# Two halves of ScalarE's and VectorE's work a chunk apart, y in a bank of its own, squares added on GpSimd, and the first feed-forward chunks in two parts, in an eight-core hybrid decoder layer

## The chip, the cores and the metric

The kernel runs on the 8 cores of one Trainium2 chip, two dies of four. There are no collectives: each core computes its own rows with all the weights. The metric is the device time in microseconds of the slowest core; the profile is that of the slowest core too, here core 6. Values are float32 throughout.

## The reference

One layer of a decoder, on a prompt of 1024 tokens and on 8 sequences of 8 new tokens, with D = 1024:

```
h  = rmsnorm(x);  u = h @ w_in                       # q, k, v (3 groups), z, x/B/C, dt, gates
A  = dilated sliding-window attention of 3 groups of 8 heads, merged
xBC = silu(causal depthwise conv of width 4);  dt = softplus(...)
y  = SSD scan of 32 heads, 4 B/C groups, state 128;  y = y + d_skip * x
y  = group_rmsnorm(y * silu(z))                      # 4 groups of 512 channels
m  = (sigmoid(ga) * (A @ w_attn_out) + sigmoid(gb) * (y @ w_ssd_out)) @ w_out
x1 = x + rmsnorm(m) * w1
f  = (silu(h2 @ w_up[:, :2816]) * (h2 @ w_up[:, 2816:])) @ w_down,  h2 = rmsnorm(x1) * w2
out = x1 + rmsnorm(f) * w3
```

Outputs are the layer's rows, the new key/value, conv and state caches.

## The kernel before

Each core computes 128 prompt rows and the 8 rows of one sample sequence (NO = 136 columns) of the output; keys, conv and states it computes over all 1032 tokens it can see. Activations have channels on partitions and tokens on columns. A weight **unit** is 128 x 1024 floats, 512 KB, streamed by SP's queue through 9 buffers `wraw`. A **chunk** is the result of one unit (two for the SSD projection) over one range of tokens in one PSUM bank. `CHUNKS` is the order of the 200-odd chunks: four groups of B (3 chunks), C (2), and four times x (3 chunks) and z (1); then gates, keys, queries, the three projections `b`, `a`, `o`, and the feed-forward `u`, `v` (gate and up, alternating) and `d`. The chunks of B, C, x and the keys are computed as three products of rounded halves: `wH` is a cast of ScalarE's (`high_part`), `wL` the rest, subtracted on GpSimd (`low_part`). z, gates and all later chunks are plain float32 matmuls, each two rows in the profile.

The order of everything else is written out as a list. `AFTER[q]` holds the steps behind chunk q; every engine goes through the same list `STEPS` in order, and its block has a function for the kinds that concern it (a table from kind to function at the end of each block). Within a step an engine waits on counters (semaphores), so whatever stands behind a waiting step in an engine's list waits with it.

The state-space part of a pair of heads p, whose z chunk is at place Z (x's three chunks are Z-3 to Z-1, the next pair's x chunks Z+1 to Z+3):

- ScalarE copies each x chunk into `craw`; at Z-1 `conv`: ScalarE writes the first tap into `cacc` (L1188), VectorE adds three (L1411).
- Z: `silu`, ScalarE on `cacc` (L1203, ends with `conv_done`), and a copy of its own rows, `xo`; `w1`: ScalarE exponentials `ce`, `etot` (L1222), VectorE differences `dr` (L1436).
- Z+1: `w2`: ScalarE exponential of `dr`, VectorE products of `ce` and `dr`.
- Z+2: `t`: TensorE transposes x (L824, L825) into X[0], X[1] and the front of X[2]; VectorE weights it into `xte`, `xdt` (L1459).
- Z+4: `s`: TensorE computes the state (L861), ScalarE copies it, VectorE finishes it (`sfin`); `zsilu`: silu of z.
- Z+5: `y`: TensorE (L876 to L884) into X[2] behind the transposed tail; VectorE adds the skip (`ypre`, L1490, ends with `y_ev`) and gates; ScalarE squares into `ysq`.
- Z+7, last pair of a group: `g`: TensorE adds the four `ysq` over partitions with a matrix of ones (L890), ScalarE square root, VectorE reciprocal (L1498) and four products `yt` (L1503).
- `tb` does for B and C what `t` does for x. For the last pair (p = 15) t, s, y come one chunk later.

For the group boundary the list of before reads (chunk 28 is the last of the first x of group 1, 29 its z):

```
25 C: conv 7, y 3 | 26 x: silu 7, cown 1 | 27 x: tb 1, g 0 | 28 x: conv 8 | 29 z: silu 8, w1 4 | 30 x: w2 4 | 31 x: t 4 | 33 z: s 4
```

In the out-projection each `mo` tile is squared (ScalarE) and summed by one matmul with ones (`os`, `sum_tile`, L1023). `n1`: root and reciprocal of the norm into `rsc`; VectorE and GpSimd make the input of the feed-forward, fpre = mo12 * rsc + xw2, in four parts (L1668, L1670; L693, L695), then VectorE x1 and ScalarE its squares. Chunk u0 starts when the first part is there. `n2`, behind v0: eight sums of x1's squares (L890), root and reciprocal `rs2`. The results of u0, v0, u1 are taken together (`TAKES`), since they need `rs2`. A chunk's PSUM bank is one of three.

Of the kernel before, what the change touches and what calls it, by code (L numbers as in the profile page):

```python
# [26 lines left out]
P = 128  # L27
# [141 lines left out]
_u0 = next(q for q, c in enumerate(CHUNKS) if c[0] == "u")  # L169
TAKES[_u0], TAKES[_u0 + 1], TAKES[_u0 + 2] = [], [], [_u0, _u0 + 1, _u0 + 2]  # L170
# [66 lines left out]
for _q in range(NC):  # L237
    for _kind, _i in [c[:2] for c in CHUNKS[max(0, _q - 1):_q]]:
        if _kind in "CBx" and chunk_of(_kind, _i) == _q - 1:
            _at(_q, "silu", _i)  # L240
            if _kind == "C":
                _at(_q, "cown", _i // 6)
# [66 lines left out]
def trunk(nc, t):  # L309
    ctx = ExitStack()  # L310
    with ctx:
# [154 lines left out]
        so_out = [sem(f"so_out{i}") for i in range(2)]  # L466
        gs_mm, gs_sqrt, gs_rec, yn_done = sem("gs_mm"), sem("gs_sqrt"), sem("gs_rec"), sem("yn_done")
# [15 lines left out]
        fo3_done = sem("fo3_done")  # L483
# [32 lines left out]
        def bank(q):  # L516
            return U[q % UB][:, 0:CHUNKS[q][4] - CHUNKS[q][3]]
# [139 lines left out]
        @block.gpsimd  # L657
        def _(pool):
            def low_hidden(c):

                for i, s in enumerate((slice(KD // 2, H_POOL), slice(0, KD // 2))):
                    pool.wait_ge(hH_done, 2 * c + i + 1)
                    pool.tensor_tensor(hL[:, s, normed(c)], xloc[:, s, normed(c)], hH[:, s, normed(c)].bitcast(F32),
                                       ALU.subtract).then_inc(hL_pool, 1)

            pool.memset(craw[0][:, :], 0.0).then_inc(pads, 1)
            pool.memset(craw[1][:, :], 0.0).then_inc(pads, 1)
            pool.wait_ge(wdt_in, 16)
# [36 lines left out]
            for kind, *a in STEPS:  # L705
                {"chunk": step_chunk, "n1": step_n1, "n3": step_n3}.get(kind, lambda *_: None)(*a)
# [3 lines left out]
        def _(pe):  # L710
# [68 lines left out]

            def step_chunk(q):  # L780
                kind, idx, src, lo, hi, segs = CHUNKS[q]
                if q >= UB:
                    taken(pe, q - UB)
# [10 lines left out]
                for s, (u, b0, b1, k0) in enumerate(segs):  # L794
# [4 lines left out]
                    for b in range(b0, b1):  # L799
# [3 lines left out]
                        if kind == "u" and idx == 0 and k in [m[0] for m in FFN]:  # L803
                            i = [m[0] for m in FFN].index(k)
                            if i < FFN_DVE:
                                pe.wait_ge(added_dve, i + 1)
                            else:
                                pe.wait_ge(added_pool, i - FFN_DVE + 1)
# [3 lines left out]
                        if kind not in WIDE:  # L812
                            mm = pe.matmul(bank(q), wraw[u % RAW][:, b * P:(b + 1) * P], SRC[src][:, k, :], start=k == 0, stop=end)  # L813
# [13 lines left out]
            def step_tb(g):  # L827
# [4 lines left out]
                behind(y_ev, "y")  # L832
# [11 lines left out]
            def step_t(p):  # L844
                n = pair_tile(p)
                pe.wait_ge(conv_done, n + 1)
                behind(b_ev, "tb")
                behind(xt_ev, "t")
                behind(y_ev, "y")
                turn(cacc[n % 2], n).then_inc(x_tr, 1)  # L850
# [13 lines left out]
            def step_y(p):  # L864
# [5 lines left out]
                behind(xt_ev, "t")  # L870
                behind(b_ev, "tb")
                pe.wait_ge(s0_in[p % 2], 16 * (p // 2 + 1))
                half = [slice(64 * e, 64 * e + 64) for e in range(2)]
                for part, (c0, c1) in enumerate(((0, P), (P, NO))):
                    for e in range(2):
                        pe.matmul(X[2][half[e], P + c0:P + c1], sT[p % 2][:, part, half[e]], ce[p % 2][:, e, c0:c1], start=True, stop=False)  # L876
                    if part == 0:
                        for j in range(PRE):
                            for e in range(2):
                                pe.matmul(X[2][half[e], P + QT * j:2 * P], xdt[p % 2][:, j, half[e]], dr[p % 2][:, e, DOFF[j]:DOFF[j] + DW[j]],  # L880
                                          start=False, stop=j == PRE - 1)
                    else:
                        for e in range(2):
                            mm = pe.matmul(X[2][half[e], P + c0:P + c1], xdt[p % 2][0:DS, PRE, half[e]], dr[p % 2][0:DS, e, ND:DR],  # L884
# [166 lines left out]
        def _(act):  # L1051
# [274 lines left out]
            for kind, *a in STEPS:  # L1326
                {"own": step_own, "dtc": step_dtc, "dt1": step_dt1, "dt2": step_dt2, "chunk": step_chunk, "conv": step_conv, "zsilu": step_zsilu, "gsig": step_gsig, "silu": step_silu, "tb": step_tb,
                 "w1": step_w1, "w2": step_w2, "s": step_s, "y": step_y, "g": step_g, "qb": step_qb,
# [5 lines left out]
        def _(dve):  # L1334
# [150 lines left out]
            def step_y(p):  # L1485
# [4 lines left out]
                dve.scalar_tensor_tensor(out=y, in0=xo[p % 2][:, :], scalar=dskip[:, p:p + 1], in1=X[2][:, P:P + NO],  # L1490
# [92 lines left out]
            def take(q):  # L1583
# [33 lines left out]
                if kind in "ud":  # L1617
# [44 lines left out]
            def step_n1():  # L1662
# [166 lines left out]
```

## Time and profile before

| | |
|---|---|
| time, median of 3 (lowest, highest) | 827.3 us (826.81, 829.15) |
| the profiled execution: time, span of core 6 | 827.83 us, 825.6 us |
| spans of the 8 cores | 816.8 to 825.6 us |
| median span, granted TensorE clock, die 0 and die 1 | 821.9 us, 0.989; 822.6 us, 0.985 |
| busy: TensorE, VectorE, ScalarE, GpSimd | 784.6, 370.3, 322.8, 147.8 us |
| DMA | 127.45 MB, mean 154 GB/s |

A row of a timeline is: start (us from the span's start), duration, engine, line, operation, out<-in, shapes, count; in brackets the idle time before it and what ended it. Matmuls are pipelined and their ends are modelled.

### The profile page before, as it was taken

Reading aid. Unit: us, or ns where it says so; the run is one execution under the profiler, and the core shown is the slowest. Engines: PE = TensorE matmul, PEld = TensorE weight load, DVE = VectorE, ACT = ScalarE, POOL = GpSimd, SP = SyncE. Lnnn points to the kernel's source line nnn. Section 1 sums busy time; section 2 is a strip of 40 time slices with the busy share of each in tenths; the row PEclk is TensorE's granted clock in tenths of the full one; section 3 lists DMA queues with packets and bytes.
Section 4 is the critical chain, followed back from the end, with each engine's and each line's share of the span. In section 5 each row is a group of like instructions: output and inputs, shape, how many; then the busy total and the mean of one; then the engine's idle time right before and its main releaser. Section 6 shows DMA issues by size and latency. Waiting matters only on the chain. (4 is left out here: it accounts for less than half of the span.)

```text
span 825.6 us, 15198 instructions; the slowest of 8 cores (816.8 to 825.6 us)
## 1 busy us (share of the span) xinstructions
PE 784.6 (95%) x6323; PEld 754.7 (91%) x6323; DVE 370.3 (45%) x736; ACT 322.8 (39%) x626; POOL 147.8 (18%) x72
## 2 busy tenths in 40 slices
PE   2798999999999999999999999999999998999996
PEld 2488999999999999999999999999999997999996
DVE  1748487657666567665665100123341255111112
ACT  2547564555545474546545322454221312000100
POOL 1481121121211112121002243634100001000001
PEclk9898999999999999999999999999999998999998
DMA  7701323423432423221346322995678684888880
GB/s 201 242 30 52 117 77 128 127 79 135 146 129 55 150 64 91 79 77 52 86 108 173 109 77 67 303 292 192 182 238 261 215 286 147 271 281 291 281 254 28
DMA packets 46420, 127.45 MB, mean 154 GB/s; under 512 B 4736, under 2 KB 17824, under 8 KB 46240
## 3 DMA queue, kind: packets, MB, share of 16 engines
q1 hardware_dynamic: 45872, 125.32, 48.5%
q8 instruction: 51, 0.84, 0.4%
q10 hardware_dynamic: 480, 1.16, 0.4%
q14 instruction: 17, 0.14, 0.1%
HBM read 122.02 MB, written 11.16 MB: 161 GB/s over the span
## 5 line engine op out<-in xcount | busy, mean ns | idle before, releaser
L817 PE MATMUL ps<-hH,wH 128*128 128x344 f32 (+3 forms) x672 | 217.5, 324 | 0.0
L819 PE MATMUL ps<-hH,wL 128*128 128x344 f32 (+3 forms) x672 | 211.7, 315 | 0.0
L818 PE MATMUL ps<-hL,wH 128*128 128x344 f32 (+3 forms) x672 | 211.5, 315 | 0.0
L514 POOL TENSOR_TENSOR wL<-wraw,wH 128x1024 fp32r<-128x1024 f32 x48 | 117.7, 2452 | 410.0 <-ACT wH L508 410.0
L1411 DVE SCALAR_TENSOR_TENSOR cacc<-craw,par,cacc 128x1035 f32<-128x1035 f32 (+1 forms) x72 | 106.8, 1484 | 53.4 <-ACT cacc L1188 51.7
L817 PEld LDWEIGHTS ps<-hH,wH 128*128 128x128 f32 x672 | 126.9, 189 | 2.6
L818 PEld LDWEIGHTS ps<-hL,wH 128*128 128x128 f32 x672 | 126.9, 189 | 0.1
L819 PEld LDWEIGHTS ps<-hH,wL 128*128 128x128 f32 x672 | 126.8, 189 | 0.0
L813 PE MATMUL ps<-mixs,wraw 128*128 128x136 f32 x832 | 101.6, 284 | 3.6 <-DVE mixs L1670 3.5
L813 PEld LDWEIGHTS ps<-mixs,wraw 128*128 128x128 f32 x832 | 100.1, 194 | 4.4 <-issue 3.2
L813 PE MATMUL ps<-ownh,wraw 128*128 128x136 f32 x704 | 89.1, 281 | 0.0
L813 PEld LDWEIGHTS ps<-ownh,wraw 128*128 128x128 f32 x704 | 84.9, 190 | 1.9 <-issue 0.9
L1151 ACT COPY craw<-ps 128x344 f32<-128x344 f32 (+3 forms) x68 | 29.1, 428 | 69.5 <-PE ps L819 69.4
L508 ACT CAST wH<-wraw 128x1024 fp32r<-128x1024 f32 x48 | 50.0, 1043 | 0.0
L1625 DVE COPY qT<-ps 128x136 f32<-128x136 f32 x12 | 3.6, 300 | 88.0 <-PE ps L813 88.0
L813 PE MATMUL ps<-ut,wraw 128*128 128x136 f32 x352 | 41.9, 279 | 0.0
L813 PEld LDWEIGHTS ps<-ut,wraw 128*128 128x128 f32 x352 | 41.3, 190 | 0.0
L729 PE MATMUL ps<-sq,consts 128*128 128x172 f32 (+1 forms) x64 | 19.2, 469 | 19.3 <-ACT sq L1059 19.3
L1203 ACT ACTIVATE cacc<-cacc 128x1035 f32<-128x1035 f32 (+1 forms) x24 | 24.0, 999 | 33.7 <-DVE cacc L1411 33.6
L817 PE MATMUL ps<-oHL,wH 128*128 128x264 f32 x128 | 37.1, 290 | 0.0
L1436 DVE TENSOR_TENSOR dr<-dr,cl 128x256 f32<-128x256 f32 (+1 forms) x64 | 16.5, 320 | 45.2 <-ACT ce L1223 45.2
L818 PE MATMUL ps<-oHL,wH 128*128 128x264 f32 x128 | 36.3, 284 | 0.0
(268 smaller groups left out, 1048.3 us busy)
## 6 DMA issues: line engine op xcount, KB each, us to landing
wraw<-w_stream_dram SPq DMA_DIRECT2D x186, 512.0 KB, 4.5
dr<-cum_scr SPq DMA_DIRECT2D x16, 328.0 KB, 3.6
xloc<-x_loc_dram SPq DMA_DIRECT2D x2, 1376.0 KB, 19.5
vraw<-cache_dram SPq DMA_DIRECT2D x9, 256.0 KB, 10.2
kt<-keys_dram SPq DMA_DIRECT2D x4, 512.0 KB, 6.8
kvs_out<-cache_dram SPq DMA_DIRECT2D x2, 992.0 KB, 7.8
xloc<-x_loc_dram SPq DMA_DIRECT2D x2, 688.0 KB, 12.2
sT<-state_ssm_dram SPq DMA_DIRECT2D x16, 64.0 KB, 3.4
```

The source lines that it names most:

```text
L508: eng.copy(wH[i % SPL][:, :], wraw[u % RAW][:, :]).then_inc(w_hi, 1)
L514: eng.tensor_tensor(wL[u % RAW][:, :], wraw[u % RAW][:, :], wH[i % SPL][:, :].bitcast(F32), ALU.subtract).then_inc(w_lo, 1)
L729: mm = pe.matmul(X[c][:, 0:width(c)], ones, sq[half][:, k, 0:width(c)], start=half == 0 and k == 0, stop=half == 1 and k == KD // 2 - 1)
L813: mm = pe.matmul(bank(q), wraw[u % RAW][:, b * P:(b + 1) * P], SRC[src][:, k, :], start=k == 0, stop=end)
L817: pe.matmul(bank(q), wh, sH[:, k, lo:hi], start=k == 0, stop=False)
L818: pe.matmul(bank(q), wh, sL[:, k, lo:hi], start=False, stop=False)
L819: mm = pe.matmul(bank(q), wl, sH[:, k, lo:hi], start=False, stop=end)
L1151: ins = act.copy(row[:, CW - 1 + lo:CW - 1 + last], b[:, 0:last - lo])
L1203: act.activation(cacc[n % 2][:, lo:CO], cacc[n % 2][:, lo:CO], ACT.Silu).then_inc(conv_done, 1)
L1411: dve.scalar_tensor_tensor(out=acc[:, lo:CO], in0=row[:, lo + i:CO + i], scalar=convp[:, tt, i:i + 1], in1=acc[:, lo:CO], op0=ALU.mult, op ...
L1436: dve.tensor_tensor(part, part, cl[:, PRE + j, hs].unsqueeze(2).to_broadcast([P, 2, DW[j]]), ALU.subtract)
L1625: dve.tensor_copy(dst, bank(q)).then_inc(by_dve, 1)
```

## The change

The steps are split. `acc` is ScalarE's first tap, at Z-1 as before; `conv` now is VectorE's three taps, at Z; `silu` moves to Z+1. For C, taps follow `acc` in the same step. `w1a` and `w2a` are ScalarE's halves, at Z and Z+2; `w1` and `w2` VectorE's, at Z+1 and Z+3. `s` at Z+4 keeps TensorE's and ScalarE's part, VectorE's is `sf` at Z+5. The square of y, `yq`, moves to Z+6, `g` to Z+8. y goes to X[4], in the bank of the norm sums, and TensorE's `t` and `tb` no longer wait for `y_ev`. GpSimd adds the squares (`yq`, `os`), so that `g` is one matmul and the norm of `o` two. Ahead of u0, TensorE multiplies the first three units by `xw2` into three banks; then u0, v0, u1 are computed from `mo12`, and VectorE puts the parts together: (bank * rsc + X[i]) * rs2 (or * silu). x1 is computed ahead of fpre. Chunks from u0 on have four banks.

The list at the group boundary becomes:

```
25 C: silu 6, acc 7, conv 7, sf 3, y 3 | 26 x: silu 7, cown 1, yq 3 | 27 x: tb 1 | 28 x: acc 8, g 0 | 29 z: conv 8, w1a 4 | 30 x: silu 8, w1 4 | 31 x: w2a 4, t 4 | 32 x: acc 9, w2 4 | 33 z: s 4, conv 9
```

The diff, cut to its core:

```diff
-TAKES[_u0], TAKES[_u0 + 1], TAKES[_u0 + 2] = [], [], [_u0, _u0 + 1, _u0 + 2]
+Q_F = next(q for q, c in enumerate(CHUNKS) if c[0] == "u")
+SUMMED = 3
+for _q in range(SUMMED):
+    TAKES[Q_F + _q] = [Q_F + i for i in range(SUMMED)] if _q == SUMMED - 1 else []
...
-        _at(_q, "conv", _i)
+        _late = int(_kind != "C")
+        _at(_q, "acc", _i)
+        _at(_q + _late, "conv", _i)
+        _at(_q + 1 + _late, "silu", _i)
+        if _kind == "C":
+            _at(_q + 1, "cown", _i // 6)
...
-    _at(_z, "w1", _p)
-    _at(_z + 1, "w2", _p)
+    _at(_z, "w1a", _p)
+    _at(_z + 1, "w1", _p)
+    _at(_z + 2, "w2a", _p)
     _late = int(_p == PAIRS - 1)
     _at(_z + 2 + _late, "t", _p)
+    _at(_z + 3, "w2", _p)
     AFTER[_z + 4 + _late].insert(0, ("s", _p))
     _at(_z + 4, "zsilu", _p)
+    _at(_z + 5 + _late, "sf", _p)
     _at(_z + 5 + _late, "y", _p)
+    _at(_z + 6 + _late, "yq", _p)
...
-        _at(_z + 7, "g", _p // XT)
+        _at(_z + 8, "g", _p // XT)
...
         def bank(q):
-            return U[q % UB][:, 0:CHUNKS[q][4] - CHUNKS[q][3]]
+            b = U[q % UB] if q < Q_F else (U + X[3:4])[(q - Q_F) % (UB + 1)]
+            return b[:, 0:CHUNKS[q][4] - CHUNKS[q][3]]
...
+            def step_y(p):            # GpSimd, kind yq
+                g, m = divmod(p, XT)
+                if m:
+                    pool.wait_ge(ysq_done, p + 1)
+                    if m > 1:
+                        pool.wait_ge(ysq_sum, (XT - 1) * g + m - 1)
+                    pool.tensor_tensor(ysq[:, 0, :], ysq[:, 0, :], ysq[:, m, :], ALU.add).then_inc(ysq_sum, 1)
+            def step_os(m):           # GpSimd
+                if 0 < m < KD - 1:
+                    pool.wait_ge(tile_sq, m + 1)
+                    if m > 1:
+                        pool.wait_ge(mo_sum, m - 1)
+                    pool.tensor_tensor(sqc[:, 0, :], sqc[:, 0, :], sqc[:, m, :], ALU.add).then_inc(mo_sum, 1)
...
+            def residual_part():
+                pe.wait_ge(xw2_done, 1)
+                pe.wait_ge(at_ev, NJ)
+                for i in range(SUMMED):
+                    u = CHUNKS[Q_F + i][5][0][0]
+                    raw_loaded(pe, u)
+                    for k in range(KD):
+                        pe.matmul(X[i][:, 0:NO], wraw[u % RAW][:, k * P:(k + 1) * P], xw2[:, k, :], start=k == 0, stop=k == KD - 1)
...
+                            act = mo12 if Q_F <= q < Q_F + SUMMED else SRC[src]
...
             def step_t(p):            # TensorE; the same in step_tb
-                behind(y_ev, "y")
             def step_y(p):            # TensorE; y into X[4] and not X[2]
-                behind(xt_ev, "t")
-                behind(b_ev, "tb")
+                behind(gs_sqrt, "g")
             def step_g(g):
-                pe.wait_ge(ysq_done, XT * (g + 1))
+                pe.wait_ge(ysq_sum, (XT - 1) * (g + 1))
                 behind(gs_sqrt, "g")
-                sums(ysq, XT).then_inc(gs_mm, 1)
+                behind(y_ev, "y")
+                sums(ysq, 1).then_inc(gs_mm, 1)
             def step_os(m):
-                pe.wait_ge(tile_sq, m + 1)
-                mm = sum_tile(m)
                 if m == KD - 1:
-                    mm.then_inc(n_mm, 1)
+                    pe.wait_ge(mo_sum, KD - 2)
+                    sum_tile(0)
+                    pe.wait_ge(tile_sq, KD)
+                    sum_tile(m).then_inc(n_mm, 1)
...
+                if Q_F <= q < Q_F + SUMMED:          # VectorE
+                    i = q - Q_F
+                    dve.tensor_tensor(dst, bank(q), rsc[:, :], ALU.mult).then_inc(part_sum, 1)
+                    dve.wait_ge(part_sum, 2 * i + 1)
+                    dve.tensor_tensor(dst, dst, X[i][:, 0:NO], ALU.add).then_inc(part_sum, 1)
+                    dve.wait_ge(part_sum, 2 * i + 2)
+                    if kind == "u":
+                        dve.wait_ge(n_root, 2)
+                        dve.tensor_tensor(dst, dst, rs2[:, :], ALU.mult).then_inc(by_dve, 1)
```

## Rows read from the trace of the kernel before

**Rows 1.** The page, busy time by engine (share of the span, instructions).
```profile
PE 784.6 (95%) x6323; PEld 754.7 (91%) x6323; DVE 370.3 (45%) x736; ACT 322.8 (39%) x626; POOL 147.8 (18%) x72
```
**Rows 2.** Waits of TensorE: who waited for whom, total us, times, longest.
```profile
PE ps L824 <- DVE ypre L1490: 3.7, 7, 0.7
PE ps L813 <- DVE mixs L1670: 3.5, 2, 3.0
PE ps L768 <- DVE du L1397: 2.6, 1, 2.6
PE ps L861 <- DVE xdt L1459: 2.3, 3, 0.8
```
**Rows 3.** Timeline of TensorE, a steady pair and the second group's first.
```profile
140.68 1.06 PE L824 MATMUL ps<-consts,cacc 128*128 128x128 f32 x8 [0.49 <-DVE ypre L1490]
...
188.06 0.32 PE L819 MATMUL ps<-hH,wL 128*128 128x344 f32 x1
188.22 2.01 PE L813 MATMUL ps<-ownh,wraw 128*128 128x136 f32 x16
...
197.59 1.03 PE L824 MATMUL ps<-consts,cacc 128*128 128x128 f32 x8
...
205.13 2.05 PE L861 MATMUL ps<-xte,btok 128*128 128x128 f32 x16 [0.76 <-DVE xdt L1459]
```
**Rows 4.** Chain that ended last, out-projection: start, us, what.
```profile
676.82 0.23 PE ps L1023 x2
```
**Rows 5.** Timelines of VectorE and GpSimd, taps beside a subtraction; one more subtraction.
```profile
166.36 5.93 DVE L1411 SCALAR_TENSOR_TENSOR cacc<-craw,par,cacc 128x1035 f32<-128x1035 f32 x3 [2.65 <-ACT cacc L1188]
...
167.34 2.52 POOL L514 TENSOR_TENSOR wL<-wraw,wH 128x1024 fp32r<-128x1024 f32 x1 [16.16 <-ACT wH L508]
...
199.18 2.59 POOL L514 TENSOR_TENSOR wL<-wraw,wH 128x1024 fp32r<-128x1024 f32 x1 [17.42 <-ACT wH L508]
```
**Rows 6.** Timeline of VectorE at the boundary from group 0 to 1.
```profile
185.50 1.00 DVE L1498 RECIPROCAL rsy<-rsy 128x136 f32<-128x136 f32 x1 [1.43 <-ACT rsy L1250]
186.54 1.18 DVE L1503 SCALAR_TENSOR_TENSOR yt<-ypre,par,rsy 128x136 f32<-128x136 f32 x4
190.38 3.96 DVE L1411 SCALAR_TENSOR_TENSOR cacc<-craw,par,cacc 128x1035 f32<-128x1035 f32 x3 [2.67 <-ACT cacc L1188]
```
**Rows 7.** Timeline of ScalarE at the same boundary.
```profile
185.09 0.37 ACT L1250 ACTIVATE rsy<-ps,par 128x136 f32<-128x136 f32 x1
...
189.10 1.25 ACT L1188 ACTIVATE cacc<-craw,par 128x1035 f32<-128x1035 f32 x1
...
194.38 1.07 ACT L1203 ACTIVATE cacc<-cacc 128x1035 f32<-128x1035 f32 x1 [2.73 <-DVE cacc L1411]
...
196.02 1.28 ACT L1222 ACT_TABLE_LOAD   x1
...
198.06 1.04 ACT L508 CAST wH<-wraw 128x1024 fp32r<-128x1024 f32 x1
```
**Rows 8.** Stretches: length, busy by engine, PEclk, DMA; core 6, then core 0.
```profile
689.00:693.90 4.90, 4.87 (x21) 4.87 (x22) 3.03 (x2) 1.11 (x1) 0.59 (x1) 0.50 0.09 33
77.00:80.00 3.00, 3.00 (x16) 3.00 (x15) 2.96 (x5) 1.18 (x2) 0.00 (x0) 0.50 0.00 0
...
70.90:76.00 5.10, 5.10 (x51) 4.83 (x52) 5.03 (x6) 1.26 (x3) 0.00 (x0) 1.00 0.00 0
```
**Rows 9.** Timeline, all engines, from the out-projection to the feed-forward.
```profile
683.11 0.30 DVE L1625 COPY mo<-ps 128x136 f32<-128x136 f32 x1 [1.26 <-PE ps L813]
...
683.81 0.50 PE L1023 MATMUL ps<-sqc,consts 128*128 128x136 f32 x2 [0.51 <-ACT sqc L1134]
...
687.29 1.25 PE L813 MATMUL ps<-mixs,wraw 128*128 128x136 f32 x4 [2.98 <-DVE mixs L1670]
...
694.73 2.02 PE L890 MATMUL ps<-sqc,consts 128*128 128x136 f32 x16
...
698.68 7.48 PEld L813 LDWEIGHTS ps<-mixs,wraw 128*128 128x128 f32 x64 [0.28 <-DVE sg L1620]
```

More of the change, by code:

```diff
@@ L168 @@
 TAKES = [[q] for q in range(NC)]
-_u0 = next(q for q, c in enumerate(CHUNKS) if c[0] == "u")
-TAKES[_u0], TAKES[_u0 + 1], TAKES[_u0 + 2] = [], [], [_u0, _u0 + 1, _u0 + 2]
+Q_F = next(q for q, c in enumerate(CHUNKS) if c[0] == "u")
+SUMMED = 3
+for _q in range(SUMMED):
+    TAKES[Q_F + _q] = [Q_F + i for i in range(SUMMED)] if _q == SUMMED - 1 else []
 UNIT_END = {}
@@ L237 @@
 for _q in range(NC):
[L238 to L242, printed above, removed]
     _kind, _i = CHUNKS[_q][:2]
     if _kind in "CBx" and chunk_of(_kind, _i) == _q:
-        _at(_q, "conv", _i)
+        _late = int(_kind != "C")
[4 more added lines that the diff above has]
+            _at(_q + 1, "cown", _i // 6)
 for _g in range(SG):
@@ L705, in _ @@
             for kind, *a in STEPS:
-                {"chunk": step_chunk, "n1": step_n1, "n3": step_n3}.get(kind, lambda *_: None)(*a)
+                {"chunk": step_chunk, "yq": step_y, "os": step_os, "n1": step_n1, "n3": step_n3}.get(kind, lambda *_: None)(*a)
         @block.tensor
@@ L778, in step_dt2 @@
                 pe.matmul(X[2][0:SH, ND:DR], du[:, NT, :], tri[:, 0:DS], start=True, stop=True).then_inc(cum_mm, 1)
+            def residual_part():
[6 more added lines that the diff above has]
+                        pe.matmul(X[i][:, 0:NO], wraw[u % RAW][:, k * P:(k + 1) * P], xw2[:, k, :], start=k == 0, stop=k == KD - 1)
             def step_chunk(q):
                 kind, idx, src, lo, hi, segs = CHUNKS[q]
+                if q == Q_F:
+                    residual_part()
                 if q >= UB:
-                    taken(pe, q - UB)
+                    taken(pe, q - UB if q < Q_F else max(Q_F - 1, q - UB - 1))
                 if (kind, idx) == ("z", 0):
@@ L802, in step_chunk @@
                             pe.wait_ge(mix_add, [m[0] for m in MIX].index(k) + 1)
-                        if kind == "u" and idx == 0 and k in [m[0] for m in FFN]:
+                        if q == Q_F:
+                            pe.wait_ge(mo12_done, k + 1)
+                        if q == Q_F + SUMMED and k in [m[0] for m in FFN]:
                             i = [m[0] for m in FFN].index(k)
                             if i < FFN_DVE:
-                                pe.wait_ge(added_dve, i + 1)
+                                pe.wait_ge(added_dve, i + 2)
                             else:
@@ L812, in step_chunk @@
                         if kind not in WIDE:
-                            mm = pe.matmul(bank(q), wraw[u % RAW][:, b * P:(b + 1) * P], SRC[src][:, k, :], start=k == 0, stop=end)
+                            act = mo12 if Q_F <= q < Q_F + SUMMED else SRC[src]
+                            mm = pe.matmul(bank(q), wraw[u % RAW][:, b * P:(b + 1) * P], act[:, k, :], start=k == 0, stop=end)
                         else:
@@ L848, in step_t @@
                 behind(xt_ev, "t")
-                behind(y_ev, "y")
                 turn(cacc[n % 2], n).then_inc(x_tr, 1)
@@ L875, in step_y @@
                     for e in range(2):
-                        pe.matmul(X[2][half[e], P + c0:P + c1], sT[p % 2][:, part, half[e]], ce[p % 2][:, e, c0:c1], start=True, stop=False)
+                        pe.matmul(X[4][half[e], c0:c1], sT[p % 2][:, part, half[e]], ce[p % 2][:, e, c0:c1], start=True, stop=False)
                     if part == 0:
@@ L879, in step_y @@
                             for e in range(2):
-                                pe.matmul(X[2][half[e], P + QT * j:2 * P], xdt[p % 2][:, j, half[e]], dr[p % 2][:, e, DOFF[j]:DOFF[j] + DW[j]],
+                                pe.matmul(X[4][half[e], QT * j:P], xdt[p % 2][:, j, half[e]], dr[p % 2][:, e, DOFF[j]:DOFF[j] + DW[j]],
                                           start=False, stop=j == PRE - 1)
@@ L883, in step_y @@
                         for e in range(2):
-                            mm = pe.matmul(X[2][half[e], P + c0:P + c1], xdt[p % 2][0:DS, PRE, half[e]], dr[p % 2][0:DS, e, ND:DR],
+                            mm = pe.matmul(X[4][half[e], c0:c1], xdt[p % 2][0:DS, PRE, half[e]], dr[p % 2][0:DS, e, ND:DR],
                                            start=False, stop=True)
@@ L1326, in _ @@
             for kind, *a in STEPS:
-                {"own": step_own, "dtc": step_dtc, "dt1": step_dt1, "dt2": step_dt2, "chunk": step_chunk, "conv": step_conv, "zsilu": step_zsilu, "gsig": step_gsig, "silu": step_silu, "tb": step_tb,
-                 "w1": step_w1, "w2": step_w2, "s": step_s, "y": step_y, "g": step_g, "qb": step_qb,
+                {"own": step_own, "dtc": step_dtc, "dt1": step_dt1, "dt2": step_dt2, "chunk": step_chunk, "acc": step_conv, "zsilu": step_zsilu, "gsig": step_gsig, "silu": step_silu, "tb": step_tb,
+                 "w1a": step_w1, "w2a": step_w2, "s": step_s, "yq": step_y, "g": step_g, "qb": step_qb,
                  "sc": step_sc, "pt": step_pt, "pv": step_pv, "kn": step_kn, "ss": step_ss, "sp": step_sp, "sa": step_sa,
@@ L1489, in step_y @@
                 dve.wait_ge(xo_done, p + 1)
-                dve.scalar_tensor_tensor(out=y, in0=xo[p % 2][:, :], scalar=dskip[:, p:p + 1], in1=X[2][:, P:P + NO],
+                dve.scalar_tensor_tensor(out=y, in0=xo[p % 2][:, :], scalar=dskip[:, p:p + 1], in1=X[4][:, 0:NO],
                                          op0=ALU.mult, op1=ALU.add).then_inc(y_ev, 1)
@@ L1666, in step_n1 @@
                 dve.wait_ge(mo12_done, KD)
+                dve.tensor_tensor(x1[:, :, :], mo1[:, :, :], rows(rsc, KD), ALU.mult).then_inc(scaled_dve, 1)
+                dve.wait_ge(scaled_dve, 1)
+                dve.tensor_tensor(x1[:, :, :], x1[:, :, :], xown[:, :, :], ALU.add).then_inc(added_dve, 1)
                 for i, (lo, hi) in enumerate(FFN[0:FFN_DVE]):
                     dve.tensor_tensor(fpre[:, lo:hi, :], mo12[:, lo:hi, :], rows(rsc, hi - lo), ALU.mult).then_inc(scaled_dve, 1)
-                    dve.wait_ge(scaled_dve, i + 1)
+                    dve.wait_ge(scaled_dve, i + 2)
                     dve.tensor_tensor(fpre[:, lo:hi, :], fpre[:, lo:hi, :], xw2[:, lo:hi, :], ALU.add).then_inc(added_dve, 1)
-                dve.tensor_tensor(x1[:, :, :], mo1[:, :, :], rows(rsc, KD), ALU.mult).then_inc(scaled_dve, 1)
-                dve.wait_ge(scaled_dve, FFN_DVE + 1)
-                dve.tensor_tensor(x1[:, :, :], x1[:, :, :], xown[:, :, :], ALU.add).then_inc(added_dve, 1)
             def step_n2():
```

12 lines of the change are left out of this document (8 added, 4 removed).

## The prediction

> **What bounds the kernel now.** I read the page first: TensorE is busy for 95% of the span [rows 1], and the weight loads that fill the rest of its time run beside it. So a microsecond counts only if TensorE gets it: work taken off TensorE, or a wait of TensorE's that goes. The list of waits by engine comes next [rows 2]. Apart from the start of the program and the dt step (2.6 us), which the change leaves alone, TensorE waits in three places: seven times for the `ypre` of the pair before (3.7 us), three times for `xdt` (2.3 us), and for `mixs` ahead of the first feed-forward chunk (3.5 us). The timeline then gives the distances from which each step below is worked out. Its first row to read is the 344-column matmul that starts at 188.06, is shown as 0.32 us long, and is followed at 188.22 by the next [rows 3]: TensorE advances 0.16 us per such row, so a gap shown as idle costs about 0.16 us more than is shown. The ten waits of the state-space part therefore cost 3.7 + 2.3 + 10 x 0.16 = 7.6 us.
>
> **The change part by part.** *y in its own bank.* `t` (transposing a pair's x) waited for `y_ev`, as the ninth transpose and y shared a bank. That is the wait in front of the row at 140.68 [rows 3]. With y in X[4] the wait is gone: six waits of 0.49 and one of 0.69. In its place `t` still needs `conv_done`, see below. Gain with the three `xdt` waits, if nothing takes their place: 7.6 us.
>
> *GpSimd adds squares.* One sum matmul is two rows, 0.23 us on the chain [rows 4]. The group norms make 16 of them and then 4: 12 x 0.23 = 2.8 us off TensorE. Of the eight in the out-projection six stand between chunks; the last two stand behind its last chunk, in the time of the copy and the square. The new first sum stands there too, so the gain is 6 x 0.23 = 1.4 us. The adds are of 136 columns each; 1024 columns take GpSimd 2.59 [rows 5], so I put one at 0.5 us or less, against 1.85 us per chunk. If an add took 1.9 us, the last would hold up the norm by what is over; I count nothing.
>
> *Halves a chunk apart.* Steady pair, time counted from the end of z's chunk. ScalarE's first tap (`acc`) keeps its place, VectorE's three taps start behind the take of z, at about 0.4, and are done at 4.4, or at 6.4 where a GpSimd subtraction falls into them: three taps take 3.96 alone [rows 6], 5.93 with one [rows 5]. The x chunk that follows ends at 6.2 (2.3 for the state step, 3.9 for the chunk). Its copy, a table load of 1.28 and the silu of 1.07 [rows 7] put `conv_done` at about 9.2, or 10.3 with a cast in between. TensorE comes to `t` at 11.4. So there is no wait, with 1 to 2 us in hand; the exponentials and `dr` products that moved to later steps are wanted at 24. ScalarE gets two more table loads per pair, as silu and exp now alternate; they lie in waits for chunks. Without that cover each load in front of `conv_done` would cost up to 1.28 us per pair. From a load's start at 196.02 to the cast at 198.06 it is 2.04 us, the load and four short activations, so 1.28 is all that it holds ScalarE. The Trainium skill (ScalarE: Activation LUTs, "What ACT_TABLE_LOAD costs") gives 1.28 us for the load and as much again for a drain, 2.66 us for a switch; with that, `conv_done` would come after TensorE in every pair, and cost some 2 us each. The 2.04 us leave no room for it, so the trace disagrees and it is not counted.
>
> *The first pair of groups 1, 2 and 3.* Here the order turns bad, since `g` moved one chunk later and the taps with it. Time is counted from the end of the last x chunk ahead of z (188.22 in the trace). Before, `g` was done by then: reciprocal at 185.50, four products to 187.7. The taps ran from 190.38, and silu from 194.38 to 195.45, +7.2; `t` came at 197.59, +9.4, without a wait [rows 3, 6, 7]. After:
> - ScalarE does `acc`, +0.9 to +2.1 as at 189.10. Then comes the square root of `g`: table load 1.28, activation 0.37, done at +3.8.
> - VectorE's queue holds `g` ahead of the z take and the taps: reciprocal 1.0, products 1.2, take 0.3 [rows 6]. The taps begin at +6.3 and not at +2.2.
> - ScalarE goes on with the exponentials of the pair (load to cast 2.04, as from 196.02 to 198.06), then the cast, 1.04 long. GpSimd starts 0.1 us behind the cast [rows 5, 7], so at +7.0, for 2.6 us, with both operands in SBUF: this falls into the taps. They are done at +12.2 and not at +10.2.
> - silu 1.07: `conv_done` at +13.3. TensorE is at `t` at +9.6 (the one sum of `g`, 0.23, is new in this stretch). It waits 3.7 us.
>
> Behind `t` on TensorE stand an x chunk, z and `s`, 5.7 us of work, within which VectorE does `w1` and the weighting; the old wait at `s` (205.13) doesn't return. Price 3 x 3.7 = 11.1 us. Bounds: without the collision 1.7 each (5.1 in all). The slowdown by a GpSimd operation is a row here; the Trainium skill (SBUF — State Buffer, "Who interferes with whom") has it that the engine which issues second blocks until the first is done. The trace agrees: three taps grew by 1.97 us beside a subtraction of 2.5.
>
> *The clock.* TensorE idle for 3.7 us is longer than any gap of this stretch before, and the traces show what such gaps do. After the 3.0 us ahead of the first feed-forward matmul at 687.29 the granted clock is 0.50, 1.2 GHz: its first four rows take 1.25 us, and it is still so from 689 to 693.9. After the 2.6 us at the dt step it is 0.50 on core 6, while core 0 with a like gap stays at 1.00 [rows 8]. So a gap of 3.7 may cost nothing more, or up to what the feed-forward gap costs: 6.6 us at half rate (687.3 to 693.9), 3.3 us. For three gaps 0 to 10 us; I take the middle, 5, as both outcomes are seen.
>
> *First feed-forward chunks in two parts.* Before: the copy of the last `mo` at 683.11, the last sum at 683.81, then reciprocal, `fpre`, first matmul at 687.29, the sums of x1 at 694.73, the first resumed chunk at 698.68 [rows 9]: 15.6 us from copy to there, 6.6 of them at the low clock. After: sum at +0.7; 24 matmuls on `xw2` at 0.23, 5.6 us, which need no norm (+6.5); two chunks on `mo12`, 3.7 (+10.2); the eight sums of x1, 1.85 (+12.1); the third chunk (+13.9). The next chunk has its fourth bank free and `fpre` ready. x1 is computed first on VectorE now, ahead of fpre, so its squares come earlier than before, when the sums at 694.73 did not wait for them either. VectorE's second reciprocal is done at +13.7, then nine short operations of 0.3 on the three chunks, to +16.6; bank 0 is wanted at +15.8 and free at +14.7. So 15.6 - 13.9 = 1.7 us. 5.6 us of matmuls more are bought with 4 us of idle time and 3.3 of low clock. If the clock fell all the same (there is only the 0.7 us gap) it would be a loss of about 2.
>
> **Sum.** 827.8 (the profiled execution; 825.6 of span and 2.2 around it) - 7.6 - 2.8 - 1.4 - 1.7 = 814.3; + 11.1 = 825.4; + 5 for the clock = 830.4. The median of the three runs is 0.5 below the profiled one, so 830 us.
>
> **Rivals.**
> - *The new wait comes, the clock holds:* 825. For it: core 0 after the dt gap. Against: core 6 lost it at both gaps, and these are longer than the dt gap. As the slowest core counts, one core on which it falls is enough. Within 0.3%.
> - *The new wait is short or absent, faster:* if the GpSimd subtraction misses the taps, 1.7 us per boundary and gaps too short to lower the clock: 827.3 - 13.5 + 5.1 = 819; with no wait at all 814. It decides at a wait of about 3.6 us per boundary with the clock held (824.8), which is why the sign hangs on it. For it: my +12.2 adds up nine durations. Against: the queue order is written, `g` ahead of the taps.
> - *Another wait in every pair:* `conv_done` has only 1 to 2 us in hand. Were it 2 us late in some ten pairs, 20 us more than 825: up to 845. Against: ScalarE's table loads fall where it waits.
> - *GpSimd's adds are late* and TensorE waits at `g` or at the last sum: they are short and have a chunk or more; 1 us at most each, 5 in all, 835.
>
> **How the numbers follow.** About 0.3% (2.5 us) is what a measurement can tell from no change: 824.8 to 829.8. Likeliest, with 0.47: the boundary wait and a clock that falls at some of the three, 826.5 to 835, two thirds of it above 829.8. Clock held: 0.18. Short or no wait: 0.22. More waits: 0.13. Slower: 0.31 + 0.12 + 0.01 = 0.44. Faster: 0.22 + 0.06 of the held clock = 0.28. Same: 0.28. The range of 8 in 10 runs from 817.5, most of the way into the short wait, to 836.5.
>
> **What would show it.** In the profile after: no `t` waits for `ypre`, no `s` for `xdt`; three waits of `t` (pairs 4, 8, 12) for the silu of the conv, 3 to 4 us each, with the taps about 6 us long behind the reciprocal of `rsy`; in the slices around 200, 290 and 385 a PEclk below 9; 4 sums of `ysq` and 2 of `mo`; `wL` ahead of `ysq` on GpSimd; TensorE without a gap from the last sum to the fourth chunk, at clock 1.00. The prediction is wrong if the wait at pairs 4, 8 and 12 is under 2 us, if the clock does not fall there, or if `conv_done` is late in steady pairs.

## The result and the profile after

Eight runs of each kernel, taken in turn on one chip: 827.97 us before (median), 830.27 us after. In some executions of every kernel the cores of a die are slower, at a lower granted clock; they are in these two medians (827.3 and 829.9 us without them), but in no ratio and no other time below. The ratio is 1.0037 with a 95% interval of 1.0027 to 1.0048, so the changed kernel is slower, by 2.2 to 4.0 us. The prediction was 830.0 us. In a later session, on another chip, the same kernel gave 829.3 against 826.3 us, a ratio of 1.0034 (1.0015 to 1.0053).

The profiled execution has spans of 822.7 to 829.5 us on its eight cores; core 4 is the slowest and the rows below are its own. First the page's busy line, which answers to [rows 1]:

```profile
PE 787.6 (95%) x6335; PEld 759.7 (92%) x6335; DVE 373.5 (45%) x742; ACT 363.5 (44%) x655; POOL 160.2 (19%) x90
```

TensorE has 12 rows more than before, two for each of six matmuls (24 in `residual_part`, less 12 sums of the groups and 6 of the out-projection), and the same busy share. The list of waits is what has changed. Who waited for whom, total us, times, longest, to be held against [rows 2]:

```profile
PE ps L864 <- ACT cacc L1242: 10.6, 3, 3.5
PE ps L793 <- DVE du L1436: 2.5, 1, 2.5
```

The seven waits for `ypre`, the three for `xdt` and the one for `mixs` are gone. One kind is new: `t` (L864) waits three times for the silu of the conv (L1242), 3.5 us as shown. Where that comes from is seen in the timeline around the first of the three, from TensorE, ScalarE, VectorE and GpSimd in turn. It answers to [rows 3, 6, 7]; the last x chunk ahead of z ends at 185.39.

```profile
185.39 0.39 PE L927 MATMUL ps<-ysq,consts 128*128 128x136 f32 x2
...
194.86 0.32 PE L859 MATMUL ps<-hH,wL 128*128 128x344 f32 x1
198.71 1.97 PE L864 MATMUL ps<-consts,cacc 128*128 128x128 f32 x8 [3.52 <-ACT cacc L1242]
...
186.27 1.25 ACT L1227 ACTIVATE cacc<-craw,par 128x1035 f32<-128x1035 f32 x1
187.54 1.28 ACT L1289 ACT_TABLE_LOAD   x1
188.83 0.38 ACT L1289 ACTIVATE rsy<-ps,par 128x136 f32<-128x136 f32 x1
...
191.27 1.05 ACT L515 CAST wH<-wraw 128x1024 fp32r<-128x1024 f32 x1
...
197.59 1.07 ACT L1242 ACTIVATE cacc<-cacc 128x1035 f32<-128x1035 f32 x1 [3.63 <-DVE cacc L1450]
...
189.24 1.00 DVE L1537 RECIPROCAL rsy<-rsy 128x136 f32<-128x136 f32 x1 [7.07 <-ACT rsy L1289]
190.28 1.17 DVE L1542 SCALAR_TENSOR_TENSOR yt<-ypre,par,rsy 128x136 f32<-128x136 f32 x4
191.37 0.29 DVE L1676 COPY zs<-ps 128x136 f32<-128x136 f32 x1
191.58 5.98 DVE L1450 SCALAR_TENSOR_TENSOR cacc<-craw,par,cacc 128x1035 f32<-128x1035 f32 x3
...
192.39 2.73 POOL L521 TENSOR_TENSOR wL<-wraw,wH 128x1024 fp32r<-128x1024 f32 x1 [12.72 <-ACT wH L515]
```

VectorE stands idle for 7.07 us, until ScalarE's root (188.83) lets it take the reciprocal. Only behind the reciprocal, four products and the take of z do the taps begin, at 191.58. GpSimd's subtraction starts at 192.39, inside them, and they take 5.98 us, not 3.96 [rows 6]. TensorE has been at `t` since about 195.0. The second and the third wait are as long: from row to row 3.7 us on all eight cores.

The stretches behind the waits answer to [rows 8]. Columns: length, busy by engine, granted clock, DMA.

```profile
190.00:194.70 4.70, 4.70 (x31) 4.70 (x31) 4.63 (x8) 3.89 (x8) 2.31 (x1) 1.00 0.27 112
...
197.80:204.40 6.60, 5.69 (x22) 5.61 (x23) 4.78 (x14) 3.77 (x6) 0.00 (x0) 0.50 0.01 2
204.60:208.00 3.40, 3.40 (x28) 3.40 (x27) 0.00 (x0) 1.53 (x4) 0.00 (x0) 1.00 0.00 0
...
296.70:300.00 3.30, 3.30 (x14) 3.22 (x15) 1.55 (x3) 2.85 (x5) 0.00 (x0) 0.50 0.00 0
...
392.40:399.00 6.60, 5.47 (x22) 5.39 (x23) 4.82 (x14) 3.98 (x6) 0.00 (x0) 0.50 0.00 0
```

The clock is at 1.00 up to each gap, at 0.50 (1.2 GHz) from near its end for 3.4 or 6.8 us, and back at 1.00. This is so at all three places on all eight cores.

The feed-forward part answers to [rows 9]; all engines, from the copy of the last `mo` on. Then two stretches of it.

```profile
688.62 0.30 DVE L1676 COPY mo<-ps 128x136 f32<-128x136 f32 x1 [1.03 <-PE ps L853]
...
689.32 0.50 PE L1061 MATMUL ps<-sqc,consts 128*128 128x136 f32 x2 [0.51 <-ACT sqc L1173]
...
689.66 5.72 PE L813 MATMUL ps<-mixa,wraw 128*128 128x136 f32 x48
...
690.27 1.00 DVE L1710 RECIPROCAL rsc<-rsc 128x136 f32<-128x136 f32 x1 [0.82 <-ACT rsc L1347]
...
695.22 3.87 PE L853 MATMUL ps<-mo,wraw 128*128 128x136 f32 x32
...
698.92 2.02 PE L927 MATMUL ps<-sqc,consts 128*128 128x136 f32 x16
...
700.78 2.02 PE L853 MATMUL ps<-mo,wraw 128*128 128x136 f32 x16
...
702.63 1.55 PE L853 MATMUL ps<-mixs,wraw 128*128 128x136 f32 x12
```

```profile
690.00:696.00 6.00, 6.00 (x54) 6.00 (x53) 5.63 (x5) 1.35 (x2) 4.49 (x4) 1.00 0.33 122
696.00:703.00 7.00, 7.00 (x63) 7.00 (x62) 3.12 (x6) 1.66 (x2) 0.83 (x1) 1.00 0.52 152
```

TensorE is never idle from the residual's part (689.66) to 703, and the clock stays at 1.00, where it fell to 0.50 before [rows 8].

**Where the time went.** The start of the state matmuls of a pair is a good landmark, since it is followed through the same work in every kernel. Distances in us between landmarks, as ranges over the cores of each profile (last column: the kernel below with `g` back in its place for all groups but the last):

```
stretch                          before        after         g back, last late
pair 0 to pair 3                 56.6          55.1          55.1
pair 3 to 4, 7 to 8, 11 to 12    38.0 each     41.7-43.0     36.4 each
pair 12 to pair 15               51.2          50.2          50.1
pair 15 to last mo copy          237.6-239.3   235.7         235.7 (two cores 235.9, 236.9)
last mo copy to last sum         134.2-135.1   133.3         133.3
```

Every stretch but the second is shorter than before. The three stretches into a new group take 41.7 to 41.8 us where the clock is low for 3.4 us and 42.7 to 43.0 us where it is low for 6.8, so they are 3.6 to 4.9 us longer, 12 to 13 us in all on a core, and that is more than the rest gives.

### The profile page after: what moved, and what is told of

Read it like the earlier page. It is cut to its first block, busy times and chain, and to the rows that moved or that the text cites. A ratio compares the mean times of both kernels' runs of the same rounds, so it can differ in the third digit from the quotient of the medians.

```text
span 829.5 us, 15272 instructions; the slowest of 8 cores (822.7 to 829.5 us)
## 1 busy us (share of the span) xinstructions
PE 787.6 (95%) x6335; PEld 759.7 (92%) x6335; DVE 373.5 (45%) x742; ACT 363.5 (44%) x655; POOL 160.2 (19%) x90
## 4 chain that ended last, share of the span: by engine, by line
PE 50%; DVE 2%; ACT 1%; issue 0%; POOL 0%; POOLq 0%; DVEq 0%; ACTq 0%
PE ps L853 27%; PE ps L857 5%; PE ps L858 5%; PE ps L859 5%; PE ps L899 1%; PE ps L1002 1%; DVE cacc L1450 1%; PE ps L813 1%; PE ps L981 1%; PE ps L864 1%; PE ps L951 0%; PE ps L1017 0%; PE ps L967 0%; PE ps L1061 0%; PE ps L964 0%
## 5 line engine op out<-in xcount | busy, mean ns | idle before, releaser
L521 POOL TENSOR_TENSOR wL<-wraw,wH 128x1024 fp32r<-128x1024 f32 x48 | 119.8, 2498 | 293.4 <-ACT wH L515 293.4
L1450 DVE SCALAR_TENSOR_TENSOR cacc<-craw,par,cacc 128x1035 f32<-128x1035 f32 (+1 forms) x72 | 118.9, 1651 | 17.7 <-ACT cacc L1227 16.0
L853 PE MATMUL ps<-mixs,wraw 128*128 128x136 f32 x784 | 91.4, 279 | 0.0
L853 PEld LDWEIGHTS ps<-mixs,wraw 128*128 128x128 f32 x784 | 91.1, 190 | 0.1
L1498 DVE TENSOR_TENSOR xte<-ps,te 128x512 f32<-128x512 f32 (+1 forms) x48 | 23.6, 547 | 31.0 <-PE ps L865 31.0
L1168 ACT ACTIVATE sg<-sg 128x136 f32<-128x136 f32 x22 | 7.0, 316 | 68.0 <-DVE sg L1671 65.8
L859 PE MATMUL ps<-oHL,wL 128*128 128x264 f32 x128 | 36.2, 283 | 0.0
```

What stands on the lines that cost most here:

```text
L521: eng.tensor_tensor(wL[u % RAW][:, :], wraw[u % RAW][:, :], wH[i % SPL][:, :].bitcast(F32), ALU.subtract).then_inc(w_lo, 1)
L1450: dve.scalar_tensor_tensor(out=acc[:, lo:CO], in0=row[:, lo + i:CO + i], scalar=convp[:, tt, i:i + 1], in1=acc[:, lo:CO], op0=ALU.mult, op ...
L1498: return dve.tensor_tensor(heads(dst), heads(src), by[:, :, 2 * p:2 * p + 2].unsqueeze(3).to_broadcast([rows, n, 2, 64]), ALU.mult)
```

## The experiments

The theory: `g` one chunk later puts the reciprocal ahead of the taps on VectorE and GpSimd's subtraction into them, `t` waits 3.7 us at pairs 4, 8 and 12, and each gap lowers TensorE's clock. The main rival: the waits come from the halves standing a chunk apart, whatever `g` does, or the clock has nothing to do with the gaps.

The first three kernels have one or two executions each, so their times say less than their profiles; the first and the third are read on cores 0 to 3. The other five have four to six.

**`g` back at its old chunk.** The changed kernel with one line undone:

```
-        _at(_z + 8, "g", _p // XT)
+        _at(_z + 7, "g", _p // XT)
```

> The changed kernel with the group norm's step g one chunk earlier again (Z+7), all else as changed. Theory: the wait of t at pairs 4, 8 and 12 comes from g standing ahead of the taps on VectorE. It then vanishes (taps begin 2.3 us and not 6.3 us behind the last x chunk), the clock holds, and what is left are the four gains, 7.6 + 2.8 + 1.4 + 1.7 = 13.5 us: 812 to 815 us. Rival: the taps are late anyway because they now stand behind the take of z: a wait of 1 to 2 us stays at each of the three places, 817 to 820 us. Rival: g has nothing to do with it: 830 us, waits of 3.7 us unchanged.

Measured: 812.7 us in one execution, with the kernel before at 825.2 to 828.1 in four. VectorE's timeline at the first boundary on core 1, with GpSimd's row behind it:

```profile
182.95 0.30 DVE L1676 COPY zs<-ps 128x136 f32<-128x136 f32 x1 [1.86 <-PE ps L853]
183.17 3.96 DVE L1450 SCALAR_TENSOR_TENSOR cacc<-craw,par,cacc 128x1035 f32<-128x1035 f32 x3
187.04 2.37 DVE L1453 COPY newc<-craw 128x6 f32<-128x6 f32 x1
...
186.24 3.15 POOL L521 TENSOR_TENSOR wL<-wraw,wH 128x1024 fp32r<-128x1024 f32 x1 [11.28 <-ACT wH L515]
```

The taps start behind the take of z and are alone. GpSimd's subtraction now falls on a copy of six columns, which takes 2.37 us and not 0.17, and which nobody waits for. The stretch from pair 3 to 4 is 36.4 us. One wait is new, in the list of waits of the same core:

```profile
PE ps L927 <- POOL ysq L702: 1.9, 1, 1.9
```

It is the sum of the last group: the squares of pair 15 come one chunk later than the others' and `g` doesn't. So the theory holds: with the halves a chunk apart as changed, the clause that moved `g` is worth some 17 us. Whether it would cost as much with the halves where they were, no run shows.

**The subtraction out of the taps.** The changed kernel, `g` where the change has it, and ScalarE's cast with GpSimd's subtraction two chunks later at the three boundaries:

```
+for _q in (30, 51, 72):
+    SPLITS[_q + 2], SPLITS[_q] = SPLITS[_q], []
```

> The changed kernel with the cast and the GpSimd subtraction of one weight unit per boundary two chunks later (behind the second x chunk after z), g as changed. Theory: the subtraction adds 2 us to the three taps. Without it the taps are 3.9 us and not 5.9 us long, the wait of t is 1.7 us and not 3.7 us, and the clock no longer falls there: 6 us for the waits and most of what the low clock cost: 816 to 820 us. Rival: the clock falls all the same at 1.7 us: 823 to 825 us. Rival: the subtraction does not hold VectorE up: nothing changes, 830 us.

Measured: 816.3 and 816.8 us. The list of waits, VectorE's taps at the first boundary and the stretch that holds the gap, core 1:

```profile
PE ps L867 <- ACT cacc L1245: 4.5, 3, 1.5
```

```profile
186.32 3.95 DVE L1453 SCALAR_TENSOR_TENSOR cacc<-craw,par,cacc 128x1035 f32<-128x1035 f32 x3
```

```profile
189.70:196.00 6.30, 4.80 (x34) 4.55 (x33) 5.49 (x16) 4.92 (x7) 0.63 (x1) 1.00 0.01 3
```

The taps stand behind the reciprocal as before, but take 3.95 us. The wait is 1.5 us as shown, 1.67 from row to row, and the clock stays at 1.00 through it. Of the 3.7 us of each wait, 2.0 go with the subtraction; the 1.7 us left are there only with `g` at its new place, as the kernel above has no wait.

**TensorE kept at work through the wait.** The changed kernel with 12 matmuls on constants, whose result nobody reads, ahead of the wait of `t` at pairs 4, 8 and 12:

```
+                if p in (4, 8, 12):
+                    for i in range(12):
+                        pe.matmul(X[2][:, 2 * P:3 * P], ident, ones, start=True, stop=True)
                 pe.wait_ge(conv_done, n + 1)
```

> The changed kernel with 12 matmuls of a 128-column identity put ahead of the wait of t at pairs 4, 8 and 12; their results are used by nobody. They take 2.6 us of the 3.7 us that TensorE waits there. Theory: t starts at the same moment as in the changed kernel, TensorE's granted clock stays at 1.00 there, and the time falls by what the low clock cost, 6 to 9 us: 821 to 824 us. Rival: the low clock behind the waits costs nothing because something else is late then: 830 us with the clock at 1.00. Rival: the matmuls delay t: above 830 us.

Measured: 824.9 us in one execution, spans of 817.5 to 820.2 on cores 0 to 3 of the profile. TensorE's timeline on core 1, and two stretches:

```profile
189.83 2.84 PE L889 MATMUL ps<-consts 128*128 128x128 f32 x24
193.52 1.09 PE L864 MATMUL ps<-consts,cacc 128*128 128x128 f32 x8 [0.84 <-ACT cacc L1245]
```

```profile
193.00:196.00 3.00, 2.48 (x19) 2.46 (x20) 2.19 (x8) 2.94 (x6) 0.00 (x0) 1.00 0.02 5
196.00:203.00 7.00, 7.00 (x53) 6.76 (x53) 4.78 (x10) 2.69 (x7) 0.00 (x0) 1.00 0.44 113
```

`t` comes no earlier, and yet the stretches into a new group are 40.2 us and not 41.7 to 43.0: the clock is at 1.00 behind the wait. So a wait costs 3.7 us, and the clock that falls in it about 1.5 or 2.6 more. For the three of a core that is 5.4 to 7.0 us (over all cores of the changed kernel's two profiles), where 6 to 9 were expected. The whole kernel, at 824.9, came out just above the 821 to 824 expected.

**The feed-forward chunks alone.** The kernel before with `residual_part`, the fourth bank, x1 ahead of `fpre` and the three-part takes:

```
+                if q == Q_F:
+                    residual_part()
...
-            return U[q % UB][:, 0:CHUNKS[q][4] - CHUNKS[q][3]]
+            b = U[q % UB] if q < Q_F else (U + X[3:4])[(q - Q_F) % (UB + 1)]
+            return b[:, 0:CHUNKS[q][4] - CHUNKS[q][3]]
```

> The kernel before with the first feed-forward chunks in two parts, the fourth bank and x1 ahead of fpre alone. Theory: 24 matmuls more, 5.6 us, against 4 us of idle time and 3.3 us of low clock: 1.7 us faster, ratio 0.998, clock 1.00 from the last sum on, no gap over 1 us there. Rival: the clock falls at the 0.7 us gap all the same: 1 to 2 us slower than before, ratio 1.002. Rival: no difference, as the 5.6 us cancel the idle time.

Measured: ratio 0.9991 (0.9970 to 1.0012), which is 0.7 us less and not to be told from nothing. The part itself does what was expected: from the last `mo` copy to the last sum 133.3 us on every core, against 134.2 to 135.1, and no low clock. But behind the last sum the span goes on for 8.5 us on every core, against 7.6 to 7.8 in the kernel before. The list of DMAs (issues, KB, median us from issue to landing) has it in the last transfer, here core 0:

```profile
y_out<-fo ACTq DMA_DIRECT2D x1, 204.0 KB, 2.8
```

and in the changed kernel, core 4:

```profile
y_out<-fo ACTq DMA_DIRECT2D x1, 204.0 KB, 1.9
```

Why the last output lands 0.9 us later in this kernel alone was not found; none of the other kernels with the same feed-forward part shows it. It takes away half or more of this edit's gain here, and nothing in the changed kernel.

**y in its own bank alone.** The kernel before, with y in `X[4]` and the waits that go with it:

```
-                behind(y_ev, "y")        # in t and in tb
...
-                behind(xt_ev, "t")       # in y
-                behind(b_ev, "tb")
+                behind(gs_sqrt, "g")
```

> The kernel before with y in its own bank alone: t and tb no longer wait for the copy-out of y, s still waits for the copy-out of xdt. By the sum of the prediction the seven waits of t of 3.7 us each are no loss of 3.7: what stands on TensorE ahead of t's taps is the same, so each gives back only what t waited past its taps, some 0.5 to 0.8 us, 7 x 0.7 = 4.8 us in all: 4.5 to 5 us under the kernel before, with the three waits of s of about 2.3 us still there. Rival (the steps have to move too for the wait to go, since the taps come late after the copy-out): under 1 us, and t now waits for the taps instead. Second rival (each wait goes whole): 7 x 3.7 = 26 us faster.

Measured: ratio 0.9958 (0.9938 to 0.9977), 3.5 us less. The waits of core 4:

```profile
PE ps L859 <- DVE xdt L1457: 2.6, 4, 0.8
```

No wait for `ypre` is left, so the halves need not move for that. The expectation mistook 3.7 and 2.3 us, the totals of seven and three waits in [rows 2], for the length of one, and its second rival of 26 us rests on that; its 4.8 us were worked out from 0.5 to 0.8 us a wait. Three groups give 56.6 - 55.2 = 1.4 us each, 4.1 in all; the seventh wait, at pair 13, went too, but `s` now waits for `xdt` a fourth time a little later, and the stretch from pair 12 to 15 is 51.2 us as before.

**The added squares alone.** The kernel before with GpSimd's adds and the shorter sums:

```
+                    pool.tensor_tensor(ysq[:, 0, :], ysq[:, 0, :], ysq[:, m, :], ALU.add).then_inc(ysq_sum, 1)
...
-                sums(ysq, XT).then_inc(gs_mm, 1)
+                sums(ysq, 1).then_inc(gs_mm, 1)
```

> The kernel before with the adds of squares on GpSimd alone. The prediction's terms: group-norm sums on TensorE from 16 to 4 tiles 2.8 us, six sums of the output projection 1.4 us: 4.2 us faster than the kernel before, with no new wait. Rival (the adds come late, the sum of a group waits for the last add, or an add on GpSimd holds up an operation on VectorE that reads two SBUF tensors): 0 to 2 us faster, with a wait for the added squares at the group's sum.

Measured: ratio 0.9945 (0.9930 to 0.9960), 4.5 us less. The waits of core 5 are those of the kernel before, and none for the squares:

```profile
PE ps L842 <- DVE ypre L1509: 3.7, 7, 0.7
...
PE ps L879 <- DVE xdt L1478: 2.3, 3, 0.8
```

The stretches into a new group are 37.3 us, 0.7 less, and from pair 15 to the last `mo` copy it is 235.5 us on every core, against 237.6 on the best cores of the kernel before: 3 x 0.7 + 2.1 = 4.2 us. The worst core of the kernel before, core 1, needs 239.3. What it loses is seen in VectorE's and TensorE's timeline there:

```profile
668.16 1.29 DVE L1636 TENSOR_TENSOR mixa<-xown,par 128x1088 f32<-128x1088 f32 x1 [2.83 <-DMA xown<-x_own_dram]
...
669.38 0.29 DVE L1625 COPY mo<-ps 128x136 f32<-128x136 f32 x1
...
670.07 0.50 PE L1023 MATMUL ps<-sqc,consts 128*128 128x136 f32 x2 [1.43 <-ACT sqc L1134]
```

VectorE waits for `x_own`'s transfer, the copy of the first `mo` stands behind it, and TensorE stood at that tile's sum. With the adds on GpSimd TensorE no longer stops there: from the first `mo` copy to the last it is 13.0 us on every core, against 14.4 to 16.1 before.

**`g` back, the last one late.** The changed kernel, with `g` earlier for the groups 0 to 2 only:

```
-        _at(_z + 8, "g", _p // XT)
+        _at(_z + 7 + _late, "g", _p // XT)
```

> The changed kernel with the group norm one chunk earlier for groups 0 to 2, as in the run with g back, and at its changed place for the last group, where that run showed a new wait of 2.09 us of the sum behind the squares of pair 15, on one core with a fall of the clock behind it. Theory (the wait at t came from g's place alone, the one at the last sum from the place of the last g alone): both are gone, 1.5 to 2.5 us under the run with g back, and 17 to 19 us under the changed kernel: 809 to 811.5 us. Rival (the last group's g is waited for by something else behind it, so its wait only moves): the same time as the run with g back, 812.7, with a gap of about 2 us a chunk later.

Measured: 810.5 us (median of four; 810.2 to 813.4), ratio to the kernel before 0.9816 (0.9796 to 0.9836): 15.2 us less than before, 18.8 less than the changed kernel in the same session. All that TensorE waits for in the list of core 2, down to 2 us, lies at the start of the program and the dt step; the stretch around the first boundary has no gap in it. Core 4 alone waits 1.1 us more for a transfer of keys, which is its 236.9 us in the table above:

```profile
PE ps L754 <- ACT sq L1098: 16.7, 3, 14.4
PE ps L774 <- POOL hL L671: 2.8, 2, 2.1
PE ps L793 <- DVE du L1436: 2.5, 1, 2.5
```

```profile
180.00:196.00 16.00, 16.00 (x111) 15.96 (x111) 13.03 (x23) 11.13 (x20) 3.17 (x1) 1.00 0.50 133
```

**The changed kernel once more**, beside these three, with no edit.

> The changed kernel itself, beside the others on one chip. Both theories: 829 to 831.5 us, three waits of 3.7 us and a clock that falls to 0.5 behind each. If the fall of the clock were an accident of the one profile, some of the three would be missing here on some cores, and the time would be 1.6 to 3.4 us less for each.

Measured: 829.3 us (826.3 to 830.4). The stretch behind the first wait, core 4:

```profile
195.00:201.70 6.70, 5.78 (x23) 5.70 (x24) 4.79 (x14) 3.77 (x6) 0.00 (x0) 0.51 0.01 2
```

The list of waits is the same, and the stretches into a new group are again 41.7 to 42.9 us on every core: the clock fell each time.

## Why the prediction came out

The likeliest case is the one that happened, with its two parts; two of its sizes were off, the clock's and the out-projection's. Step by step:

- *The ten waits, 7.6 us.* All are gone. Nine of them gave what was put down: 1.4 us in each of three groups with y's bank alone, 0.9 at each boundary with the halves moved too (37.3 us with the squares alone, 36.4 with everything but `g`'s move; no run has the halves' move by itself). The tenth, at pair 13, moved to `s` with y's bank alone and is gone in the whole change (51.2 to 50.2 us from pair 12 to 15).
- *Squares, 4.2 us.* Measured alone at 4.5; 4.2 by the stretches. On other cores up to 1.7 us more came, as TensorE no longer stands behind `x_own`'s transfer. The prediction did not see that: it read the out-projection on core 6, one of three cores on which this stretch loses nothing.
- *Feed-forward, 1.7 us.* 0.9 to 1.8 by the stretches. The steps fell due as written: the parts on `xw2` end 6.6 us behind the `mo` copy at 688.62 (predicted 6.5), the sums of x1 start at +10.3 (10.2), the fourth chunk at +14.0 (13.9).
- *Steady pairs.* Predicted 1 to 2 us in hand. On core 4 the silu of a steady pair ends at 137.32 and TensorE comes to `t` at 139.52, 2.2 us later; the others have 1.3 to 2.2, but the first pair of the program 0.7 and the last 0.6. The extra table loads (83 in all, 54 before) were hidden, as said:

```profile
134.96 1.28 ACT L1242 ACT_TABLE_LOAD   x1
136.25 1.07 ACT L1242 ACTIVATE cacc<-cacc 128x1035 f32<-128x1035 f32 x1
...
139.52 1.03 PE L864 MATMUL ps<-consts,cacc 128*128 128x128 f32 x8
```

- *The new wait, 3 x 3.7 us.* Three gaps of 3.69 us from row to row. Counted from 185.39, the taps start at +6.2 (predicted +6.3), GpSimd at +7.0 (+7.0), the silu ends at +13.3 (+13.3). Without the subtraction 1.7 us of it are left, with `g` back nothing.
- *The clock, 5 us.* This term was too small: 5.4 to 7.0. The prediction took the middle of 0 and 10 as the gap at the dt step lowered the clock on core 6 and not on core 0. Those were two cores of eight: on the other six the trace of the kernel before has it at 0.50 behind that gap too (76.2 to 78.0 us), and behind the gap ahead of the feed-forward it fell on all eight. Behind the new gaps it fell on every core every time. The rival that had the clock hold at 825 us has fallen with that, and the kernel with TensorE kept at work shows the same from the other side: no idle 3.7 us, no fall.

So 830.3 is near 830.0 partly by luck, as two errors cancel. The gains were put down at 13.5 us; the kernel without the new wait came 15.2 us (13.6 to 16.9) under the kernel before, and the stretches give up to 1.7 us of the difference to the out-projection. The clock took back up to 2 us more than was put down.

The rival on the other side (819 us without the collision, 814 without the wait) had its prices nearly right: 816.5 us with the subtraction moved away, 812.7 with `g` back. Its condition did not come, as the order in the queues is written out and holds. The rival of a wait in every pair did not come, nor did late adds, except that with `g` at its old place the last add of the last group costs 1.9 us. The changed order has no such wait, so `g`'s move is right for that one group, as the kernel with only the last `g` late shows.

## What to carry to other kernels

When a small step is moved by one chunk, list what its engine has queued behind it, and time the first of these against the engine that waits. Here a reciprocal of 1 us, waiting 7 us for its root, held the taps of the next tile, and turned 15 us of gain into a loss of 3. A wait that leaves TensorE idle for several microseconds can also be paid for in its clock; where it can't be removed, look at the granted clock behind such waits on every core before the price is written down.

## What the runs showed of the hardware

- After each gap of 3.69 us TensorE's granted clock was 0.50 for 3.4 or 6.8 us, on 8 cores of 8, three times each, in two sessions. After gaps of 1.67 us it did not fall: all eight cores need the same 38.2 us for each of the three stretches. After one of 2.09 us (the kernel with `g` back) it was 1.00 on cores 0 to 3 and 0.50 on cores 4 and 5; whether the gap alone did that is open. With 2.84 us of the gap filled by matmuls it was 1.00 on cores 0 to 3. In the kernel before it fell on all eight cores behind the 3.0 us ahead of the feed-forward, and on all but core 0 behind the 2.6 us of the dt step.
- Three taps of 1035 columns take 3.96 us alone and 5.93 to 5.98 beside a GpSimd subtraction; a copy of six columns beside one takes 2.37 us and not 0.17. The Trainium skill (SBUF — State Buffer, "Who interferes with whom") has the engine that issues second block until the first is done. The copy's row, which ends with the subtraction (189.4), agrees.
- A table load costs what its own row shows: load at 187.54, 1.28 us, the root at 188.83. The Trainium skill (ScalarE: Activation LUTs, "What ACT_TABLE_LOAD costs") adds a drain about as long again. These rows have no room for it, and they decide here.
- The last output's transfer took 2.8 or 2.9 us in one kernel, on all cores, and 1.9 to 2.3 in the others; the cause is open.
